# A decoder trunk's ends and its decay: prompt in two column halves, output turned tile by tile, decay by sums and exponentials

## What was changed

Four things change.

1. **Start.** The decode rows are loaded ahead of the prompt and count in `const_in`. The prompt comes as two DMAs, features 0 to 511 (`x_in`) and 512 to 1023 (`x_more`); PE waits for the second only before tile 4. ACT runs two one-column activations on `cr` first, so that its function table is loaded there. Behind each tile's copy ACT makes the tile's high part for half 0 at once, and DVE the low part one tile later; the two weight units come behind tiles 4 and 5. For half 0 the entry then has only the squares left.
2. **Decay.** The sigmoids of the prompt stay as they are; only the decode columns get the exponential in `act_lora`. DVE's scans add instead of multiplying, and ACT makes `tt = exp(+0.6065 * sum)` and `pp = exp(-0.6065 * sum)`, two of 128x512 for each m, in `act_decode`: m = 0 behind the exponential of branch 1, m = 1 behind the key copies of branch 2. DVE's eight reciprocals, two links and the `pend` copies behind the scans go; `dve_rw_decay` begins with a wait for ACT and its `pend` copy.
3. **End.** PE turns each tile as soon as its half of the residual is ready: two row groups per tile behind half 0, three behind half 1, each row group in banks of its own. ACT's copies follow in that order, and SP waits for the counts that answer to it.
4. Counters follow (`de_ready` 5 a layer, `cum_ready`, `dve_step` 202).

```diff
+                act.activation(cr[:, 0:1], vn[:, 0:1], ACT.Square)
+                act.activation(cr[:, 1:2], vn[:, 0:1], ACT.Copy)
                 for c in range(KC):
                     act_first(act, c)
-                    if c >= KC - 2:
-                        act_unit(act, u0 + c - (KC - 2))
+                    act_h_high(act, e, n, 0, c)
+                    if c in (4, 5):
+                        act_unit(act, u0 + c - 4)
...
+        def dve_first_rows(dve, pre, u0):
+
             for c in range(KC):
                 dve.wait_ge(S("x_t"), c + 1)
                 dve.tensor_copy(hT[:, c, SEQ:TOK], ps[:, 2 * (c % 2) + 1, 0:DEC]).then_inc(S("x_dec_out"), 1)
+                if c >= 1:
+                    dve_h_low(dve, 0, pre, 0, c - 1)
+                if c in (5, 6):
+                    dve_unit(dve, u0 + c - 5)
+            dve_h_low(dve, 0, pre, 0, KC - 1)
+            dve_unit(dve, u0 + 2)
...
-            sp.dma_start(xin, a["x_prompt"].rearrange("b (i p) n -> p (b i) n", p=P)).then_inc(S("x_in"), 16)
-            sp.dma_start(xin_d, a["x_sample"].rearrange("b t n -> (b t) n")).then_inc(S("x_in"), 16)
+            sp.dma_start(xin_d, a["x_sample"].rearrange("b t n -> (b t) n")).then_inc(S("const_in"), 16)
+            for n, name in enumerate(("x_in", "x_more")):
+                s = slice(n * 512, (n + 1) * 512)
+                sp.dma_start(xin[:, :, s], a["x_prompt"][:, :, s].rearrange("b (i p) n -> p (b i) n", p=P))\
+                    .then_inc(S(name), 16)
...
+            for h in range(2):
+                for c in range(KC):
+                    pe.wait_ge(S("h_ready"), 16 * (ENDS - 1) + 8 * h + c + 1)
+                    for i in Y_ROWS[h]:
+                        if i == QT and c % 4 == 0:
+                            pe.wait_ge(S("y_out"), 4)
+                        m = P if i < QT else DEC
+                        ins = pe.transpose(ps[0:m, y_bank(i, c // 4), c % 4 * P:(c % 4 + 1) * P],
+                                           hT[:, c, i * P:i * P + m], ident)
+                        if c % 4 == 3:
+                            ins.then_inc(S("x_t"), 1)
...
-            link(act.activation(wdec, wdec, ACT.Exp, scale=-float(np.exp(-0.5))))
+            link(act.activation(wdec[:, :, SEQ:TOK], wdec[:, :, SEQ:TOK], ACT.Exp, scale=-DECAY))
...
-                    ins = dve.tensor_tensor_scan(pp[:, m, s], wdec[:, m, s], wdec[:, m, s], 1.0, ALU.mult, ALU.bypass)
-                link(ins)
-                dve.tensor_copy(pend[:, m], pp[:, m, 0:SEQ].rearrange("p (c t) -> p c t", t=CH)[:, :, CH - 1])
-            else:
-                m, h = (part - 10) // 2, slice(part % 2 * SEQ // 2, (part % 2 + 1) * SEQ // 2)
-                link(dve.reciprocal(tt[:, m, h], pp[:, m, h]))
-
+                    ins = dve.tensor_tensor_scan(pp[:, m, s], wdec[:, m, s], wdec[:, m, s], 0.0, ALU.add, ALU.bypass)
+                ins.then_inc(S("cum_ready"), 1)
+
+        def act_rw_decay(act, T, m):
+
+            act.wait_ge(S("cum_ready"), at("cum_ready", m + 1))
+            act.activation(tt[:, m, 0:SEQ], pp[:, m, 0:SEQ], ACT.Exp, scale=DECAY)
+            act.activation(pp[:, m, 0:SEQ], pp[:, m, 0:SEQ], ACT.Exp, scale=-DECAY).then_inc(S("de_ready"), 1)
...
+            dve.wait_ge(S("de_ready"), at("de_ready", 3 + m))
+            dve.tensor_copy(pend[:, m], pc[:, m, :, CH - 1])
```

More of the change, by code:

```diff
@@ L445, in act_entry @@
                 for k in range(KC):
-                    act_h_step(act, e, n, h, k)
+                    if e == 0 and h == 0:
+                        act_h_square(act, e, h, k)
+                    else:
+                        act_h_step(act, e, n, h, k)
                     if (h, k) in splits:
@@ L485, in dve_entry @@
             if e == 0:
-                for u in range(2):
-                    dve_unit(dve, u0 + u)
-            for h in range(2):
+                dve_first_rows(dve, pre, u0)
+            for h in range(1 if e == 0 else 0, 2):
                 if e:
@@ L787, in pe_last @@
             pe.wait_ge(S("f_out"), outs_before(ENDS + 1))
-            for i in range(QT + 1):
-                m = P if i < QT else DEC
-                pe.wait_ge(S("h_ready"), 16 * (ENDS - 1) + (KC if i < 2 else 2 * KC))
-                if i >= 2:
-                    pe.wait_ge(S("y_out"), 2 * i - 2)
-                for n in range(2):
-                    for c in range(4):
-                        ins = pe.transpose(ps[0:m, 2 * (i % 2) + n, c * P:(c + 1) * P],
-                                           hT[:, 4 * n + c, i * P:i * P + m], ident)
-                    ins.then_inc(S("y_t"), 1)
@@ L799, in act_last @@
-        def act_last(act):
-            for i in range(QT + 1):
-                m = P if i < QT else DEC
-                for n in range(2):
-                    act.wait_ge(S("y_t"), 2 * i + n + 1)
-                    act.activation(big[0:m, i * D + n * 512:i * D + (n + 1) * 512], ps[0:m, 2 * (i % 2) + n, :],
-                                   ACT.Copy).then_inc(S("y_out"), 1)
+            for h in range(2):
[9 more added lines that the diff above has]
+                            ins.then_inc(S("x_t"), 1)
@@ L807, in sp_last, with act_last @@
+        def act_last(act):
+            done = 0
+            for h in range(2):
+                for n in range(2):
+                    for i in Y_ROWS[h]:
+                        m = P if i < QT else DEC
+                        done += 1
+                        act.wait_ge(S("x_t"), KC + done)
+                        act.activation(big[0:m, i * D + n * 512:i * D + (n + 1) * 512], ps[0:m, y_bank(i, n), :],
+                                       ACT.Copy).then_inc(S("y_out"), 1)
         def sp_last(sp):
@@ L1825, in dve_decode @@
             dve_decode_max(dve, T, link, 1)
-            dve_rw_keys(dve, T, link, 10)
             dve_decode_weigh(dve, T, link, 1)
@@ L1830, in dve_decode @@
             dve_decode_turned(dve, T, link, 1)
-            dve_rw_keys(dve, T, link, 11)
             dve_rw_decode(dve, T, link, 3)
             dve_decode_max(dve, T, link, 2)
-            dve_rw_keys(dve, T, link, 12)
             dve_decode_weigh(dve, T, link, 2)
@@ L1849, in dve_decode @@
             dve.sem_inc(reach("oD_ready"), 1)
-            dve_rw_keys(dve, T, link, 13)
             dve_rw_decay(dve, T, link, 1)
@@ L2017, in dve_rw_keys @@
                 dve.wait_ge(*stage("w_ready"))
-            elif part < 10:
+            else:
                 m = part - 8
```

30 lines of the change are left out of this document (21 added, 9 removed).

## The program it belongs to

```python
def wkv7_step(S, inp):
    r, w, k, v, kk, a = inp
    sk = jnp.einsum('bhvk,bhk->bhv', S, -kk)
    S = S * w[:, :, None, :] + sk[..., None] * (kk * a)[:, :, None, :] + v[..., None] * k[:, :, None, :]
    return S, jnp.einsum('bhvk,bhk->bhv', S, r)
...
    w_log = -jax.nn.softplus(-(p['rw_w0'] + jnp.tanh(wd) @ p['rw_w2']).astype(f32)) - 0.5
    decay = jnp.exp(-jnp.exp(w_log))
...
    for l in range(DEPTH):
```

## The kernel as it stood

| what | value |
|---|---|
| median of 3 runs | 2600.44 us (2597.75 to 2601.44) |
| the profiled execution | 2599.79 us, of which the span is 2598.0 us |
| PE busy, share of the span | 95% |
| DVE busy, ACT busy | 53%, 34% |
| time from the first instruction to PE's first matmul of the entry | 25.57 us |
| time from PE's last matmul of the body to the end of the span | about 19 us |

### Its profile

The page is one execution under the profiler, slowest core; times in us unless marked ns, Lnnn a source line. Parts: engine busy times, 40 slices in busy tenths (PEclk is TensorE's granted clock), DMA queues, the critical chain, the costliest instruction groups (busy, mean ns, idle before and its releaser), DMA issues.

```text
span 2598.0 us, 54335 instructions
## 1 busy us (share of the span) xinstructions
PE 2460.7 (95%) x23419; PEld 2335.8 (90%) x23419; DVE 1380.5 (53%) x2017; ACT 877.4 (34%) x1530; POOL 28.5 (1%) x34
## 2 busy tenths in 40 slices
PE   7999999998878899999999999999988889999998
PEld 6999999996568899999989999999756788999998
DVE  3444326876776664442264442279676866544423
ACT  4222224225631342222242222241466224322222
POOL 0000000010000000000000000000100000000000
PEclk9999999997999999999999999999979999999998
DMA  3333333513020223333323333343301111333332
GB/s 111 89 89 90 91 91 98 119 50 98 1 67 16 87 66 93 93 89 90 90 80 92 89 90 89 97 122 90 92 24 38 43 34 55 98 96 89 89 94 70
DMA packets 406502, 206.97 MB, mean 80 GB/s; under 512 B 51732, under 2 KB 403774, under 8 KB 406256
## 3 DMA queue, kind: packets, MB, share of 16 engines
q1 hardware_dynamic: 406336, 204.55, 27.7%
HBM read 197.86 MB, written 11.30 MB: 81 GB/s over the span
## 4 chain that ended last, share of the span: by engine, by line
PE 84%; DVE 11%; ACT 3%; issue 1%; DMA 0%; DVEq 0%; SPq 0%; ACTq 0%
PE ps L555 21%; PE ps L558 21%; PE ps L556 21%; PE ps L329 2%; PE ps L330 2%; PE ps L331 2%; PE ps L292 2%; PE ps L365 1%; PE ps L1416 1%; PE ps L1432 1%; PE ps L1471 1%; DVE wks L1542 1%; PE ps L2104 1%; PE ps L1452 1%; PE ps L2151 1%
## 5 line engine op out<-in xcount | busy, mean ns | idle before, releaser
L555 PE MATMUL ps<-xnH,wH 128*128 128x260 f32 x3232 | 845.7, 283 | 8.3 <-DVE wL L543 4.9
L556 PE MATMUL ps<-xnL,wH 128*128 128x260 f32 x3232 | 840.9, 282 | 0.0
L558 PE MATMUL ps<-xnH,wL 128*128 128x260 f32 x3232 | 650.5, 283 | 0.0
L555 PEld LDWEIGHTS ps<-xnH,wH 128*128 128x128 f32 x3232 | 609.7, 189 | 11.7 <-ACT rstd L409 5.9
L556 PEld LDWEIGHTS ps<-xnL,wH 128*128 128x128 f32 x3232 | 607.7, 188 | 0.2
L543 DVE TENSOR_TENSOR wL<-nat,wH 128x1024 fp32r<-128x1024 f32 (+1 forms) x336 | 390.0, 1182 | 397.6 <-ACT wH L539 396.5
L558 PEld LDWEIGHTS ps<-xnH,wL 128*128 128x128 f32 x3232 | 497.7, 188 | 0.0
L539 ACT ACTIVATE wH<-nat 128x1024 fp32r<-128x1024 f32 (+1 forms) x336 | 343.2, 1024 | 422.7 <-DMA nat<-in_ffn_down 193.9
L556 PE MATMUL ps<-actL,wH 128*128 128x260 f32 x1296 | 338.8, 283 | 0.0
L555 PE MATMUL ps<-actH,wH 128*128 128x260 f32 x1296 | 338.8, 283 | 0.0
L558 PE MATMUL ps<-actH,wL 128*128 128x260 f32 x1296 | 261.1, 283 | 0.0
(11 more groups left out here) (378 smaller groups left out, 3285.7 us busy)
## 6 DMA issues: line engine op xcount, KB each, us to landing
nat<-in_ffn_gate SPq DMA_DIRECT2D x88, 512.0 KB, 3.6
nat<-in_ffn_up SPq DMA_DIRECT2D x88, 512.0 KB, 3.6
nat<-in_ffn_down SPq DMA_DIRECT2D x64, 512.0 KB, 4.0
nat<-in_w_in SPq DMA_DIRECT2D x36, 512.0 KB, 3.7
nat<-in_ffn_down SPq DMA_DIRECT2D x32, 384.0 KB, 3.4
nat<-in_w_out SPq DMA_DIRECT2D x48, 128.0 KB, 2.7
big<-in_cmp_w SPq DMA_DIRECT2D x16, 256.0 KB, 5.5
nat<-in_w_in SPq DMA_DIRECT2D x16, 256.0 KB, 3.1
```

Source lines behind the costliest of these rows:

```text
L555: pe.matmul(out, wH[:, slot(u), k, :], x[:, t], start=first and k == 0, stop=False)
L556: pe.matmul(out, wH[:, slot(u), k, :], xl[:, k0 + k, t], start=False, stop=False)
L558: ins = pe.matmul(ps[:, bank + h, 0:HALF], wL[:, slot(u), k, :], x[:, half(h)], start=False, stop=last and k == nk - 1)
```

## A guess before measuring

The chain lies 84% on PE, so gains were sought only where PE waits: start 5.8, decay 7.6 and end 2.4 sum to 15.8 us, from the profiled 2599.8 to 2584.0, range 2578 to 2589.

## Measured

The kernel now needs 0.67% less time.

The changed kernel takes 2581.62 us (median of 5 executions, 2578.45 to 2584.77), the kernel before 2599.97 beside it: a ratio of 0.9933, 95% interval 0.9919 to 0.9946. The forecast was 2584.0, with 2578 to 2589 as its range; 18.4 us were gained where 15.8 had been summed. The profiled execution took 2580.2, its span 2578.4.

The account below looks back on a forecast made before the run.

Parts of the forecast that it names:

- Start, 5.8 forecast: Program start: PE begins at 8.5, the entry near 20.6 instead of 25.57; 5.0 plus 0.8 us won.
- The 0.8 stall: PE's wait of 0.81 at 35.20 for a DVE low part, behind the entry; claimed to go, 0.8 us won.
- fast clock at the start: Rival: entry starts at PE's fast pace after a shorter pause, 3.0 us more, 2581.0; chance 0.13.
- Decay, 3.8 a layer forecast: Decode stage of the mixer: four DVE reciprocals of 1.75 go per layer, 3.8 us won each, 7.6 in all.
- the first and third place: Removed reciprocals ahead of DVE's weighing of branches 1 and 2: DVE goes on 1.1 us sooner at each.
- the second place: Removed reciprocal behind branch 1's turned copies: its 1.75 us becomes waiting for PE's broadcast, nothing won.
- the fourth: Removed reciprocal ahead of the key scaling for m = 1: whole 1.75 won on DVE, which then meets PE near 774.0.
- the exponentials: Four added ACT activations of 128x512 a layer, 1.1 us a pair: claimed covered, uncovered 1.1 each.
- Rival (b): Decode stage: PE holds it, broadcasts and stacks at slow pace in both layers, gain 2 x 2.3, 2587.0; chance 0.08.
- End, 2.4 forecast: Program end: last copies 3.8 us sooner, but two row groups stored at once; span ends at 2595.6, 2.4 won.
- (c): Chunk stage: shifted waits leave PE at the lower clock, 12.5 us lost in each layer, 2609; chance 0.04.
- (d): Behind each stage: weights landing too late take the gains back, about 2598; chance 0.03.

Follow-up runs that it names:

- e4_one_load: The changed kernel with the prompt loaded in one DMA again, decode rows still ahead and the new ACT and DVE order kept: 2583.17 us, ratio 0.995.

## Review

### Why the prediction was right, and where it was off

**Start, 5.8 forecast, 7.5 measured** (51.06 to 43.59 at the first norm, means of three and seven profiles). The mechanism was as told. The entry was won by 5.8 (25.56 to 19.76), not 5.0: the load let PE begin at 7.7 rather than 8.5. The 0.8 stall went. The other 0.9 lies between entry and norm: the half-pace stretch, which the sum had at no change, fell from 5.9 to 4.5 on these means, worth some 0.7 by half its length. The rival "fast clock at the start" did not come: every entry behind transposes began at half pace; what came was a shorter slow stretch. Its ground was not as firm as the prediction had it: in `e4_one_load` the pace did rise during the transposes, and was lost again behind the pause that followed., which the prediction cites for the column's 1.00 beside half-pace products, end before the first product; the window of the products reads 1.00 as well:

```profile
26.00:31.00 5.00, 5.00 (x21) 4.62 (x21) 0.61 (x2) 1.54 (x4) 0.00 (x0) 1.00 0.00 0
```

**Decay, 3.8 a layer forecast.** From the mixer's last 128x8 reciprocal to the attention's join the stage took 58.9 on the mean of six cases without the new decay (57.5 to 60.6) and 54.3 of sixteen with it (52.7 to 55.9): 4.6, with about 1.1 either way from the scatter; at equal clock 4.0. So 3.8 holds within what can be told. Step by step: DVE goes on 1.2 sooner at the first and third place (1.1 forecast), which no run tested one by one; the second place is worth nothing, and became waiting; at the fourth DVE and PE meet; the key copies behind ACT's exponentials still wait for PE, so that the exponentials are covered. Rival (b) falls with the wait of 1.66. The first profile's 5.0 in layer 0 and 2.0 in layer 1 were one edit; the stage varies by 3 us with that edit, and PE's clock as the reason is likely and not shown.

**End, 2.4 forecast, 1.85 measured** (8.85 to 6.98 from the last additions' start, means of three and eight profiles). The last copy came 2.4 behind the addition, not 2.2, and the two stores behind it took 3.8 to the end, not 3.6; one of the three profiles before had a faster end of its own (8.65).

**The sum.** 7.5 + 2 x 4.6 + 1.85 = 18.6, against 18.4 and 19.5 in the two measurements; at equal clock 15.7 for the parts, and 16.1 and 14.5 for the whole. So the mechanisms were as forecast, while their sizes were off both ways, start and decay too low and the end too high, and that 15.8 agrees so well with the equal-clock values is partly luck. What the raw gain has above them goes with the mean granted clock: where both were run again the kernel before had 0.9791 and the changed kernel 0.9813. But on the three other chips the kernel before had 0.9806 to 0.9817, so that the change itself raises this mean is not shown. Rivals (c) and (d) did not show. The range was right although the prediction gave the spread a microsecond: executions of one kernel differ by more than the unknown costs did.

**Open.** When an execution falls to half pace in the prompt's attention was not settled: the stretch from the block ahead of the mixer to its last 128x8 reciprocal varies from 266.5 to 269.3 in layer 0 and from 263.2 to 268.1 in layer 1, with or without the change. PE turns tiles there between short pauses, and no fill was tried.

### What to carry to other kernels

Follow the release, not the share: of two reciprocals of the same length, the one ahead of the step that frees another engine cost its time, the one behind it nothing. Where a stage has two engines that meet, a delay of the one counts at once: 1.75 more on DVE held PE for 1.66; the other way round was not tried. And look at the mean granted clock before a difference of 0.3% is put down to an edit: filling PE's pauses with matmuls that nobody reads, with the half row groups (0.8), was worth 2.6 and 4.6 us at equal clock against the changed kernel's two levels, and the higher mean clock came on top.

### What the runs showed of the hardware

- A pause of 2 to 3 us left PE at its lower level in about six of ten cases behind it (14 of 22 behind 2.93, 13 of 24 behind 2.09), each for a cost of 2.7 and 1.7 us; with matmuls in the pause it was none of 6 and none of 4.
- Transposes can raise PE's clock, but at the start they seldom did: ten us of them left a tile at 1.11 in 12 of 13 profiles, and in one the eighth took 0.66. At the end, with nothing but transposes, the granted clock went from 0.50 to 1.00 in all 14.
- The same f32 128x128 turn is one instruction as a transpose and two as a matmul: 1.11 and 2.08 for four at the lower level, 1.16 for the latter at the higher.
- At the start the granted clock's column reads 1.00 (26 to 31 us, above) while products run at half pace. The trace's own clock record has its first entry at 31.60 there and at 23.11 in the changed kernel, where the pace doubles: ahead of the first entry the pace of like instructions tells the level, not the column.
- A table load can run ahead of its instruction's wait: at 0.74, though the activation that needs it ran at 5.15. In the kernel before the first load ran at 12.41, behind PE's first tile; what decides was not tested.
- An estimate: a mean clock lower by 0.001 is some 5.2 us more at half pace (0.001 x 2 x 2580), which would cost 2.6 where PE sets the pace; it cost 1.4, so about half of that time seems to lie where PE does not.
